# A hybrid decoder step on one core: the compression network's first layer cut into four runs between rope rotations, and the head outputs turned ahead of the last value product

**Trace summary.** One profiled execution on the slowest core, in us unless ns is written; L12 is line 12 of the kernel. 1 busy time (PEld: TensorE's weight loads), 2 busy tenths in 40 slices (PEclk: granted clock), 3 DMA queues, 4 the chain that ended last, 5 costly groups with the idle time before them and its releaser, 6 DMA issues.

```text
span 2816.1 us, 39807 instructions
## 1 busy us (share of the span) xinstructions
PE 2473.0 (88%) x15802; PEld 2097.7 (74%) x15802; DVE 1713.8 (61%) x2018; ACT 1127.3 (40%) x1370; POOL 365.4 (13%) x160
## 2 busy tenths in 40 slices
PE   5997798688999999889967977978699999999993
PEld 5996686334999999879956853358588888888883
DVE  6853765424554044188347555153699898989895
ACT  4441000353422122144420015432477777777773
POOL 2330000000433333233300000011100000000001
PEclk9997898696999999989969887959799999999997
DMA  4210311300223353122202113010999999999993
GB/s 151 79 62 16 129 53 52 122 24 16 91 82 100 111 157 100 52 80 87 62 37 93 53 77 114 8 37 30 371 420 396 378 386 377 387 381 379 388 373 113
DMA packets 115996, 452.29 MB, mean 161 GB/s; under 512 B 12834, under 2 KB 47522, under 8 KB 86370
## 3 DMA queue, kind: packets, MB, share of 16 engines
q1 hardware_dynamic: 110882, 431.92, 41.7%
q0 software_dynamic: 2624, 9.44, 1.0%
q10 hardware_dynamic: 2304, 8.39, 0.7%
HBM read 415.00 MB, written 42.95 MB: 163 GB/s over the span
## 4 chain that ended last, share of the span: by engine, by line
PE 79%; DVE 11%; ACT 4%; issue 2%; DMA 2%; POOL 1%; another core or an unknown queue 1%; SPq 0%; DVEq 0%; ACTq 0%; POOLq 0%; PEldq 0%
PE ps_buf L516 31%; PE ps_buf L2381 12%; PE ps_buf L2385 6%; PE ps_buf L2412 6%; PE ps_buf L2418 3%; PE ps_buf L1167 3%; PE ps_buf L1202 2%; ACT arena L1741 2%; PE ps_buf L1657 2%; PE ps_buf L1691 1%; PE ps_buf L1155 1%; PE ps_buf L1844 1%; PE ps_buf L2396 1%; PE ps_buf L1646 1%
## 5 line engine op out<-in xcount | busy, mean ns | idle before, releaser
L516 PE MATMUL ps_buf<-xh_buf,whl_buf 128*128 128x288 f32 x3392 | 612.6, 301 | 35.6 <-DVEq L165 31.8
L2503 DVE TENSOR_TENSOR ring_lo<-ring,high_buf 128x2048 fp32r<-128x2048 f32 (+2 forms) x288 | 594.5, 2108 | 51.9 <-ACT high_buf L2459 49.7
L2459 ACT CAST high_buf<-ring 128x2048 fp32r<-128x2048 f32 (+2 forms) x288 | 503.0, 1764 | 127.5 <-PE ps_buf L2385 68.8
L516 PEld LDWEIGHTS ps_buf<-xh_buf,whl_buf 128*128 128x128 f32 x3392 | 507.3, 191 | 47.0 <-issue 28.6
L504 POOL TENSOR_TENSOR whl_buf<-arena,whl_buf 128x1024 fp32r<-128x1024 f32 (+1 forms) x114 | 297.6, 2611 | 560.5 <-ACTq L165 560.1
L516 PE MATMUL ps_buf<-xl_buf,whl_buf 128*128 128x288 f32 x1696 | 368.3, 299 | 0.0
L501 ACT CAST whl_buf<-arena 128x1024 fp32r<-128x1024 f32 (+1 forms) x114 | 124.7, 1094 | 481.5 <-PE ps_buf L516 470.0
L2381 PE MATMUL ps_buf<-high_buf,xbh_buf 128*128 128x512 f32 (+1 forms) x768 | 289.8, 377 | 5.6 <-ACT high_buf L2459 5.6
L2381 PE MATMUL ps_buf<-high_buf,xbl_buf 128*128 128x512 f32 (+1 forms) x768 | 288.3, 375 | 0.0
L516 PEld LDWEIGHTS ps_buf<-xl_buf,whl_buf 128*128 128x128 f32 x1696 | 275.6, 191 | 0.0
L2385 PE MATMUL ps_buf<-ring_lo,xbh_buf 128*128 128x512 f32 (+1 forms) x768 | 196.1, 377 | 0.0
(11 more groups left out here) (536 smaller groups left out, 3596.9 us busy)
## 6 DMA issues: line engine op xcount, KB each, us to landing
ring<-d_moe_up SPq DMA_DIRECT2D x128, 1024.0 KB, 7.8
ring<-d_moe_dn SPq DMA_DIRECT2D x80, 1024.0 KB, 7.4
ring<-d_moe_up SPq DMA_DIRECT2D x64, 768.0 KB, 6.5
arena<-d_w_in SPq DMA_DIRECT2D x54, 512.0 KB, 3.6
arena<-d_w SPq DMA_DIRECT2D x44, 512.0 KB, 3.7
arena<-d_w SPq DMA_DIRECT2D x16, 704.0 KB, 4.0
arena<-d_pages_c SPq DMA_DIRECT2D x64, 128.0 KB, 2.1
cols_buf<-d_w_out SPq DMA_DIRECT2D x16, 512.0 KB, 3.6
```

The source lines that it names most:

```text
L516: last = nc.tensor.matmul(ps_buf[0:rows, b + a_, 0:HALF], w, m[:, a_ * HALF:(a_ + 1) * HALF], start=start, stop=stop)
L2459: ac.copy(high_part(n), ring[:, 2048 * slot:2048 * slot + unit_cols(n % BLOCK_UNITS)])\
L2503: ve.tensor_tensor(low_part(n), ring[:, at:at + unit_cols(n % BLOCK_UNITS)], high_part(n).bitcast(F32), ALU.subtract).then_inc(S("moe_lo"), 1)
```

**Old kernel.**

- median of 3 runs: 2809.19 us (2806.61 to 2819.05)
- profiled execution, its time: 2817.97 us
- its span: 2816.1 us
- TensorE busy: 2473.0 us, 88%
- VectorE busy: 1713.8 us, 61%
- ScalarE busy: 1127.3 us, 40%
- TensorE's mean granted clock: 0.904 of full speed

**Computes.**

```
h_ml = head_norm(h_ml, ml_norm_w[l], ML_NORM_EPS) * jax.nn.sigmoid(ml_o)
...
h_rw = (head_norm(out, rw_ln_w[l], RW_GN_EPS) + rw_ln_b[l] + bonus) * g
...
q_rot = rope(q_raw, pos)                      # keys of two branches too
...
hid = jax.nn.silu(jnp.einsum('bcjgf,jfe->bcjge', blocks, cmp_w1))
ckv = jnp.einsum('bcjge,jed->bcjgd', hid, cmp_w2)
...
x = x + jnp.concatenate([h_ml, h_rw, h_ns], -1) @ w_out[l]
```

**Modification.** It touches the recurrence's tail, the end of the first half and the compression stage of both layers. The mLSTM's head outputs (m = 0) are turned between `rw_x_pe(4)` and `rw_y_pe(3)`, and `hn_dve(0)` goes ahead of `rw_samples_dve`. The recurrence's head outputs (m = 1) are turned ahead of the value product (1, 1): the sample tile before `rw_add_pe`, the other four tiles after it. The sum of product (1, 0) moves ahead of the samples' state on VectorE, since (1, 1) now writes the same banks 4 and 5; the sum of (1, 1) moves over the half's end into the compression stage. There the keys' first layer is cut into four runs of eight matmuls (16 records), one after each pair of rotations and one behind the value-row transposes. The second layer's value products come first, then the two key products, each behind a silu of its own. On ScalarE the eight small copies (L1586) go ahead of the copies of value rows.

```diff
-        hsq = Space(n_buf, 0, 1280).take(20, HD)
+        hsqs = [Space(b_, 0, 1280).take(20, HD) for b_ in (n_buf, x_buf)]
...
             rw_x_pe(4)
+            pe.wait_ge(S("hn_done"), 1)
+            for i in range(5):
+                last = hn_turn_pe(0, i, 2 if i == 4 else 0, 0)
+            last.then_inc(S("hn_T"), 1)
             rw_y_pe(3)
...
+        HID_BANK = (0, 2, 4, 4)
...
             hidden_pe(1, 0).then_inc(S("rw_hid"), 1)
+            pe.wait_ge(S("hn_out"), 1)
+            pe.wait_ge(S("hn_done"), 2)
+            hn_turn_pe(1, 4, 0, 256)
             rw_add_pe()
             pe.wait_ge(S("rw_tile"), len(TILES))
             pe.wait_ge(S("rw_state"), len(TILES))
+            for i in range(4):
+                last = hn_turn_pe(1, i, 6, 0)
+            last.then_inc(S("hn_T"), 1)
+            pe.wait_ge(S("rw_hid_out"), 1)
             hidden_pe(1, 1).then_inc(S("rw_hid"), 1)
-            hn_pe(1)
-            hn_pe(0)
...
             rw_tokens_dve(v, umask, XU[0:64, 1, :], "rw_umask")
+            hn_dve(v, 0)
             rw_samples_dve(v)
...
             for k in range(1, 7):
                 head_norm_step(v, 1, k)
+            ve.wait_ge(S("rw_hid"), 1)
+            hidden_sum_dve(v, 2, S("rw_hid_out"))
             ve.wait_ge(S("rw_add"), 1)
...
             def rope_pe(r_):
+                if r_ == 1:
+                    pe.wait_ge(S("cmp_first"), 1)
                 if r_ >= 2:
                     pe.wait_ge(S("rope_out"), r_ - 1)
-                wide(4 + 2 * (r_ % 2), tb("rot"), cols[:, ROPED[r_][0], :]).then_inc(S("rope_rot"), 1)
+                wide(rope_bank(r_), tb("rot"), cols[:, ROPED[r_][0], :]).then_inc(S("rope_rot"), 1)
 
             rope_pe(0)
             rope_pe(1)
-            hidden_pe(0, 0).then_inc(S("cmp_hid"), 1)
+            hidden_half_pe(0, 0, 0)
             rope_pe(2)
             rope_pe(3)
-            hidden_pe(0, 1).then_inc(S("cmp_hid"), 1)
+            hidden_half_pe(0, 0, 1).then_inc(S("cmp_hid"), 1)
             rope_pe(4)
             rope_pe(5)
+            hidden_half_pe(0, 1, 0)
             pe.wait_ge(S("rope_out"), 6)
...
             last.then_inc(S("at_vrows"), 1)
+            hidden_half_pe(0, 1, 1).then_inc(S("cmp_hid"), 1)
...
-            pe.wait_ge(S("at_rows_out"), 1)
-            pe.wait_ge(S("cmp_silu"), 4)
+            pe.wait_ge(S("cmp_silu"), 2)
...
-            last.then_inc(S("cmp_kv"), 1)
+            last.then_inc(S("cmp_values"), 1)
+            for g in range(2):
+                pe.wait_ge(S("cmp_silu"), 3 + g)
+                pe.matmul(ps_buf[64 * g:64 * g + 64, g, 0:9 * CMP], cw2[:, 0, :], hid[:, g, :], start=True, stop=True)\
+                    .then_inc(S("cmp_keys"), 1)
...
+            hidden_sum_dve(v, 3, S("cmp_first"))
+            for r_ in range(4):
+                rope_dve(r_)
+            ve.wait_ge(S("cmp_hid"), 1)
+            hidden_sum_dve(v, 0, S("cmp_sum"))
+            rope_dve(4)
+            rope_dve(5)
             v(ve.memset(cvbd, 0.0))
             v(ve.memset(ckT[:, 9 * CMP:], 0.0))
-
+            ve.wait_ge(S("cmp_hid"), 2)
+            hidden_sum_dve(v, 1, S("cmp_sum"))
             ve.wait_ge(S("at_gates"), 1)
...
-                    eng.wait_ge(S("rw_hid"), 1)
-                    hidden_sum_dve(v, 2)
                     hn_dve(v, 1)
-                    eng.wait_ge(S("rw_hid"), 2)
-                    hidden_sum_dve(v, 3)
-                    hn_dve(v, 0)
                     eng.wait_ge(S("rw_outs"), 32)
```

More of the change, by code:

```diff
@@ L1197, in rw_pe, with hidden_half_pe @@
             rw_y_pe(4)
-        def hidden_pe(j, g):
[L1200 to L1204, removed]
+        HID_BANK = (0, 2, 4, 4)
+        def hidden_half_pe(j, g, half):
+            for p_ in range(8):
+                last = nc.tensor.matmul(bank(HID_BANK[2 * j + g] + half, 9 * 32 + 8), cw1[j][:, 8 * half + p_, :],
+                                        ckb[:, :, j, g, 8 * p_:8 * p_ + 8], start=p_ == 0, stop=p_ == 7)
+            return last
+        def hidden_pe(j, g):
+            hidden_half_pe(j, g, 0)
+            return hidden_half_pe(j, g, 1)
         def hidden_values_pe():
@@ L1222, in hidden_sum_dve @@
             h = hid[:, u, :].rearrange("p (s c) -> p s c", c=CMP)
-            v(ve.tensor_copy(posb[:, u:u + 1], ps_buf[:, 2 * u, 288:289]))
-            v(ve.tensor_tensor(posb[:, u:u + 1], posb[:, u:u + 1], ps_buf[:, 2 * u + 1, 289:290], ALU.add))
-            both = [bank(2 * u + half, 9 * 32).rearrange("p (s c) -> p s c", c=32) for half in range(2)]
+            b = HID_BANK[u]
+            v(ve.tensor_copy(posb[:, u:u + 1], ps_buf[:, b, 288:289]))
+            v(ve.tensor_tensor(posb[:, u:u + 1], posb[:, u:u + 1], ps_buf[:, b + 1, 289:290], ALU.add))
+            both = [bank(b + half, 9 * 32).rearrange("p (s c) -> p s c", c=32) for half in range(2)]
             v(ve.tensor_copy(h, both[0][:, :, 0:CMP]))
@@ L1512, in hn_act, with hn_turn_pe, rope_bank @@
             a(nc.scalar.activation(var, var, ACT.Sqrt), S("hn_root"))
[L1514 to L1517, removed]
+        def hn_turn_pe(m, i, b, at):
+            n = TILES[i][1]
             for j in range(2):
-                for i, (t0, n) in enumerate(TILES):
-                    o = ps_buf[:, 2 * j, t0:t0 + n] if i < 4 else ps_buf[:, 2 * j + 1, 0:n]
-                    last = pe.transpose(o, HB[0:n, m, i, P * j:P * j + P], ident[0:n, 0:n])
-                last.then_inc(S("hn_T"), 1)
+                o = ps_buf[:, b + j, P * i:P * i + P] if i < 4 else ps_buf[:, b, at + 64 * j:at + 64 * j + 64]
+                last = nc.tensor.transpose(o, HB[0:n, m, i, P * j:P * j + P], ident[0:n, 0:n])
+            return last
         ROPED = [(CNQ, 0), (CNQ + 1, 1), (CNQ + 2, 2), (CNQ + 3, 3), (CSK, None), (CWK, None)]
+        def rope_bank(r_):
+            return 6 - 2 * (r_ % 2)
         def cmp_pe():
@@ L1574, in cmp_act @@
                           cols[64:88, CGATE, SEQ:T].rearrange("p (b t) -> p b t", t=TS)), S("at_gspread"))
+            ac.wait_ge(S("cmp_first"), 1)
             for u in (2, 3):
                 a(ac.activation(hid[:, u, :], hid[:, u, :], ACT.Silu, bias=posb[:, u:u + 1]), S("cmp_silu"))
+            ac.wait_ge(S("cmp_sum"), 1)
+            a(ac.activation(hid[:, 0, :], hid[:, 0, :], ACT.Silu, bias=posb[:, 0:1]), S("cmp_silu"))
+            ac.wait_ge(S("rope_out"), 4)
+            for w, src in ((0, None), (1, qrot)):
+                for i in range(4):
+                    s_ = cols[:, CNQ + i, SEQ:T] if src is None else qrot[:, i, SEQ:T]
+                    dst = qrs[:, w, :].rearrange("p (b i t) -> p b i t", i=4, t=TS)[:, :, i, :]
+                    a(ac.copy(dst, s_.rearrange("p (b t) -> p b t", t=TS)))
             ac.wait_ge(S("at_vrows"), 1)
```

45 lines of the change are left out of this document (20 added, 25 removed).

**Estimate beforehand.** TensorE was taken to bound 79% of the span, with TensorE and VectorE alternating in the touched stages. Half's end -9.5, compression stage -27.2 and attention's opening -2 sum to -38.7 us, from 2809.19 to 2770.5; range 2759 to 2790.

**After the run.** New time over old: 0.9844, so faster.

The changed kernel takes 2767.33 us (median of 4 runs, 2764.26 to 2770.75), the kernel before 2814.12 beside it (4 runs, 2806.61 to 2819.83): a ratio of 0.9844, 95% interval 0.9823 to 0.9866. That is 46.8 us (37.7 to 49.8 by the interval); the forecast was 38.7. The profiled execution took 2764.26 us, with a span of 2762.3.

What follows compares the result with a forecast made beforehand.

Steps and rivals of the forecast that it cites:

- a TensorE wait before the samples' products: Sign that the forecast is wrong, at the first half's end: TensorE waiting ahead of the sample tokens' products; no size given.
- Gone from behind the samples' state: -7.5: First half's end, per layer: all behind the samples' state but twelve VectorE operations and the semaphore clearing goes, -7.5 us.
- `rw_add_pe` ... 0.8 us before they are reached: 0: First half's end: two turns ahead of `rw_add_pe` cost +0.3 us; their head norm is ready 0.8 us earlier, wait 0.
- `hn_dve(0)` ... 2.63 us idle: 0: Tail, VectorE: `hn_dve(0)`, 2.2 us with hand-overs, fits into 2.63 us of idling for the last tile, cost 0.
- Ten turns: +2.2 and +2.7: Tail: ten turns between x of tile 4 and y of tile 3 count in full, +2.2 us layer 0, +2.7 layer 1.
- The last product has 2.5 us to spare: 0: First half's end: product (1, 1) ends at 461.0, VectorE at 463.5, before the shift, so eight turns ahead cost 0.
- state DMA: 0: First half's end: the state's DMA, issued behind the samples' state, lands after 4.0 us, 1.7 to spare, cost 0.
- Compression stage 35.0: Compression stage: 35.0 us from its start instead of 48.6, -13.6 per layer, -27.2 us in all.
- Attention's opening: -1 per layer: Attention's start: pause about 3 us, first products partly at the high clock, -1 us per layer, bounds 0 and -3.5.
- Low clock under the tail: Rival, chance 0.14: turns delay layer 0's clock rise, tail 13.7 instead of 10.8 us, +3.4, 2773.9 us.
- The last product becomes the bound: Rival, chance 0.11: product (1, 1) at half clock takes 16.2 us, ends 5.6 behind VectorE, +11.2 both layers, 2781.7 us.
- The clock under the split runs: Rival: low clock from product (1, 1) through the compression stage, 58.6 us, about 2831; chance 0.03, partly low 0.04.

**Why the prediction was right, and where its steps were off.**

The forecast case held: 2770.5 us said, 2767.33 measured. That the two lie 3.2 us apart is in part luck: the change was 8.1 us larger than forecast, and the kernel before, timed again beside it, was 4.9 us slower than the median the forecast started from. On the touched places it said -36.7 us (without attention's opening), the first pair of traces -46.1, two pairs -42.1. The tail and the half's end, said at -9.5, gave -15.2 in the first pair: y at a higher clock -6.2, cheaper turns -1.8, the new wait +2.4. The compression stages, said at -27.2, gave -31.0. One of the prediction's own signs of being wrong did appear, a TensorE wait before the samples' products. By its own steps:

- **"Gone from behind the samples' state: -7.5".** Right. From the twelve operations to the restart it is 7.26 and 7.25 us (456.40 to 463.66; 1611.02 to 1618.27), 7.3 said.
- **"`rw_add_pe` ... 0.8 us before they are reached: 0" and "`hn_dve(0)` ... 2.63 us idle: 0".** These two steps failed. Both covers were read where the tail was slow. In the changed kernel VectorE is free at 437.28 us and ScalarE's copy is done at 438.79, which leaves 1.5 us for the 2.18 of `hn_dve(0)`; in layer 1 it is 1.3 (1590.13 to 1591.38). So the head norm begins 1.4 and 1.7 us behind the start of product (1, 0), where it had been 0.5. It takes 8.7 us, and the product at the full clock 8.24: even with the old 0.5 it would end 1.0 us behind it. The wait of 2.33 us is thus about half `hn_dve(0)` and half the product's own speed; in layer 0, with the product at 9.60, it is 0.71. From product (1, 0) to the restart -7.2 was said, -7.0 and -5.1 came. Nor did the step reckon with the clock behind such a wait, which added 1.7 us in layer 1. Moving the samples' products ahead of the wait took 2.7 back in layer 1.
- **"Ten turns: +2.2 and +2.7".** 1.3 and 1.8 (427.71 to 429.00; 1580.05 to 1581.85). Sized at the low clock in layer 1 and halfway to it in layer 0, they ran mostly at the full one. The turns in the pause show that they count in full, as said.
- **Tail at an unchanged clock.** Not a term of mine: y to product (1, 0) fell from 10.8 and 13.7 us to 9.3 and 9.1. In the repeated kernel before it is 12.0. Of the 16 tails with the turns ahead of y, in eight kernels' traces, 15 took 9.0 to 9.6 us for this; of the 10 without them 2 did. The association is strong; a mechanism isn't shown, since the two kernels with the turns in the pause had 9.1 twice in the one and 13.5 twice in the other.
- **"The last product has 2.5 us to spare: 0" and "state DMA: 0".** Right. Product (1, 1) ends at 459.82 and 1615.92, VectorE at 462.8 and 1617.4; SyncE's clearing follows VectorE by 0.9.
- **"Compression stage 35.0".** 33.4 and 32.9. The order of events is as written: TensorE is free at 20.2 us from the start (20.6 said), VectorE's last rotation at 20.7 (21.1), the last run ends at 26.0 (26.9), the gates at 26.5 (27.4). Of the 1.6 us too much in layer 0, 0.9 are there before the gates end, with the turns at 1.3 instead of 1.7 among them, 0.2 was added by hand-overs, and 0.9 are the value products: 1.0 us a group at the full clock, 1.5 said, taken from a stretch that was partly at the lower one; two groups 2.1 instead of 3.0. The copies took 4.4, as said.
- **"Attention's opening: -1 per layer".** This failed: 7.04 us, nothing won. TensorE's clock was 1.00 through the value products and fell in the pause, which was still 4.03 us and not the 3 I had put; and where the copies on ScalarE made it 2.35 the clock fell all the same, at the pause's end or while TensorE was already at work again.

The rivals: **"Low clock under the tail"** didn't come; layer 0 stayed at 1.00 and layer 1 rose while TensorE was turning:

```profile
1580.00:1581.00 1.00, 1.00 (x7) 0.95 (x6) 0.42 (x1) 0.00 (x0) 0.00 (x0) 0.50 0.00 0
1581.00:1582.00 1.00, 1.00 (x8) 0.76 (x7) 0.00 (x0) 0.00 (x0) 0.00 (x0) 0.93 0.00 0
```

These are two windows of layer 1, the granted clock third from the end: 0.50 in the first microsecond of the turns and 0.93 in the second. The Trainium skill ("TensorE: Matmul & The Clock Gate", "Part 4: PE-mode transpose") has transposes not count as busy in the same way. This trace shows only that the clock rose while ten of them ran, over 1.8 us, and that in layer 0 ten took 1.36 us at a granted clock of 1.00; what they count for when alone isn't shown. **"The last product becomes the bound"** didn't come: 8.14 and 8.79 us. **"The clock under the split runs"** didn't come either. The windows from the first run to the gates, layer 0 and layer 1 (the granted clock is the third number from the end):

```profile
467.36:490.20 22.84, 22.30 (x96) 16.82 (x94) 13.73 (x24) 6.21 (x16) 0.00 (x0) 0.98 0.37 152
```

```profile
1621.90:1644.00 22.10, 21.57 (x94) 16.31 (x92) 13.80 (x23) 6.27 (x16) 0.00 (x0) 1.00 0.38 154
```

TensorE is busy for 22.30 of 22.84 us at a clock of 0.98. The Trainium skill ("TensorE: Matmul & The Clock Gate", "A second HAM failure mode: psum-queue depth-cycling") has the clock swing where TensorE idles briefly and often between groups of matmuls. With one pause of 0.54 us in that stretch, this trace doesn't show what frequent pauses would do.

**What to carry to other kernels.**

Where two engines take turns at the end of a stage, look for the work of the next stage that one of them could do in the other's pauses, and cut the filler so that each piece is as long as the other engine's share: here the cut of one product was worth 5.3 us of 15 in a stage. When work is put under an idle time, read how long that idle time is at either clock, not in the one trace at hand: an idle time on VectorE that comes from TensorE's slowness is gone when TensorE is fast. A new wait on TensorE can cost more than its own length: here 2.33 us of waiting were mostly followed by work at the low clock, 1.7 us more. And a stage's own time in the trace is a far sharper measure than the kernel's: gains of 3 us a layer stood plainly in the stages and not at all in runs that lie 10 to 30 us apart.

**What the runs showed that I had not expected.**

The same 518 matmuls of the sample attention stand in stages of 42.2 to 48.7 us, at mean clocks of 0.73 to 0.53. At attention's opening the clock fell within every pause of 4.03 us, and with a pause of 2.35 it fell too, in five of six cases only when TensorE was already working again: there the first group won 0.3 to 2.4 us of its 7.04, and as much as 0.5 in three openings with a pause of 4.58. Small f32 products gain nearly fully from the clock: fifteen records of 128x64 took 1.81 us before at a granted clock of 0.50, and 1.02 after at 1.00.
